# One hybrid layer on eight cores: the order of ScalarE, GpSimd and SyncE around each block's merge, and a tile-by-tile output stage

## The diff under test

Six edits. (1) In the merge of NB and S0 to S2, ScalarE evacuates the first group's gates (eight tanh) before it squares the next block's tiles, and VectorE scales those tiles after the first group's gated products. (2) outward: squares, roots and residual sums run staggered by tile, on ScalarE, GpSimd and VectorE. (3) After S3, only the first of its four late tiles is turned before the FFN of S2; the others are turned at parts 3, 7 and 11 of that FFN, and S3's edge column waits for the first tile alone. (4) GpSimd calls `spread` after the block's norms, once a merge instead of twice, and in the prompts' attention four times instead of eight: of the 29 groups, 15 and not 20 are issued by the end of P0, 22 and not 29 by the end of P1, and the last seven fall in NB. (5) SyncE stores the accumulators of NB's attention (Nscr, on whose DMA the prompts' attention waits by `nmv`) before P0's new keys and values. (6) The prompts' own merge keeps its order, but for the spread.

```diff
@@ -240,6 +240,7 @@
     FFN_PARTS = (NFC + 2) * 4 + 9 * 5
     LATE = 6
     EARLY = 10
+    LATER = {3: 1, 7: 2, 11: 3}
 
     def parts(t):
         return FFN_PARTS + 2 + mix[t["m"] - 1]["nt"]
@@ -771,7 +772,8 @@
                 c = beat
                 if c < NFC:
                     if c == 0:
-                        normed()
+                        if not (tail and t is S2):
+                            normed()
                         if sample:
                             w.wait_ge("halo", t["f"] - 1)
                     if c % 2 == 0:
@@ -904,13 +906,14 @@
             projections(t, mix[m - 1] if m else None)
             attention(t)
             merge(t, mix[m + 1] if m + 1 < len(mix) else None)
-        for s in range(NT):
-            trans()
+        last = (6, 7, 0, 1, 2, 3, 4, 5)
+        trans()
         ticks["h2", S3["m"]] = w.at("tick")
         for t in (S2, S3):
             ticks["tail", t["f"]] = w.at("tick")
-            for _ in ffn(t, (6, 7, 0, 1, 2, 3, 4, 5)):
-                pass
+            for i, _ in enumerate(ffn(t, last)):
+                if t is S2 and i in LATER:
+                    trans(lambda *a: fbank(*a, banks=last))
 
 
     def act_program(e, sem):
@@ -1104,9 +1107,8 @@
 
         def merge(t, nxt):
             Tn, nt, m = t["T"], t["nt"], t["m"]
-            if nxt:
+            if t["kind"] == "p":
                 pre_stats("pre", nxt["m"], nxt["nt"])
-            if t["kind"] == "p":
                 for s in range(nxt["nt"]):
                     evac(hT, s, scA, 0, nxt["ci"], [norm_release(nxt["m"])])
                 return outward(t)
@@ -1122,6 +1124,8 @@
                         if k >= 4:
                             w.wait_ge("mT", k - 3)
                         e.activation(out=buf[:, blk, 0:Tn], in_=PB[psb[name, k]][:, 0:Tn], func=AF.Tanh, scale=0.5).then_inc(sem[name], 1)
+                if g == 0 and nxt:
+                    pre_stats("pre", nxt["m"], nxt["nt"])
                 if g == 1 and nxt:
                     for s in range(nxt["nt"]):
                         evac(hT, s, scA, 0, nxt["ci"], [norm_release(nxt["m"])])
@@ -1129,18 +1133,21 @@
 
         def outward(t):
             nt, m = t["nt"], t["m"]
-            for s in range(nt):
-                k = n("x1s")
-                for g in range(2):
-                    q = n("mo")
-                    w.wait_ge("p_mo", q + 1)
-                    if k >= 4:
-                        w.wait_ge("x1", k - 3)
-                    c = 64 + 8 * (k % 4)
-                    square(PB[psb["mo", q]], st[:, c + g:c + g + 1], "pss")
-            for s in range(nt):
-                w.wait_ge("x1", w.at("x1s") - nt + s + 1)
-                stats(("x1", m, s))
+            k0 = w.at("x1s")
+            for s in range(nt + 2):
+                if s < nt:
+                    k = n("x1s")
+                    for g in range(2):
+                        q = n("mo")
+                        w.wait_ge("p_mo", q + 1)
+                        if k >= 4:
+                            w.wait_ge("x1", k - 3)
+                        c = 64 + 8 * (k % 4)
+                        square(PB[psb["mo", q]], st[:, c + g:c + g + 1], "pss")
+                if 2 <= s:
+                    if s - 2 < nt:
+                        w.wait_ge("x1", k0 + s - 1)
+                        stats(("x1", m, s - 2))
 
         def ffn(t):
             f0 = NFC * t["f"]
@@ -1240,11 +1247,11 @@
             projections(t, mix[m - 1] if m else None)
             attention(t)
             merge(t, mix[m + 1] if m + 1 < len(mix) else None)
-        for s in range(NT):
-            h2_evac(S3, s)
+        h2_evac(S3, 0)
         for t in (S2, S3):
-            for _ in ffn(t):
-                pass
+            for i, _ in enumerate(ffn(t)):
+                if t is S2 and i in LATER:
+                    h2_evac(S3, LATER[i])
 
 
     def dve_program(e, sem):
@@ -1622,7 +1628,7 @@
                 gated_a(t, g, tga)
                 gated_b(t, g, tga, tgb)
                 if g == 0 and nxt:
-                    for s in range(2, nxt["nt"]):
+                    for s in range(nxt["nt"]):
                         normed(("pre", nxt["m"], s))
                     for s in range(nxt["nt"]):
                         evac(hT, s, scA, 0, nxt["ci"], [norm_release(nxt["m"])])
@@ -1653,21 +1659,25 @@
             nt, m = t["nt"], t["m"]
             w.wait_ge("mT", w.at("mb"))
             w.wait_ge("gl", 16 * t["ci"])
-            for s in range(nt):
-                for g in range(2):
-                    q = n("mo")
-                    w.wait_ge("pss", q + 1)
-                    e.tensor_tensor(out=tgs[:, s, g * 512:(g + 1) * 512], in0=PB[psb["mo", q]], in1=GM[:, g * 512:(g + 1) * 512],
-                                    op=ALU.mult).then_inc(sem["mog"], 1)
-            for s in range(nt):
-                k = n("x1s")
-                slot, use = xuse["x1", m, s]
-                w.wait_ge("prs", k + 1)
-                w.wait_ge("xld%d" % slot, 16 * (use + 1))
-                w.wait_ge("mog", w.at("mo") - 2 * (nt - 1 - s))
-                c = 64 + 8 * (k % 4)
-                e.scalar_tensor_tensor(out=xb[slot][:], in0=tgs[:, s, :], scalar=st[:, c + 3:c + 4], in1=xb[slot][:], op0=ALU.mult,
-                                       op1=ALU.add).then_inc(sem["x1"], 1)
+            q0 = w.at("mo")
+            for s in range(nt + 1):
+                if s < nt:
+                    for g in range(2):
+                        q = n("mo")
+                        w.wait_ge("pss", q + 1)
+                        e.tensor_tensor(out=tgs[:, s, g * 512:(g + 1) * 512], in0=PB[psb["mo", q]], in1=GM[:, g * 512:(g + 1) * 512],
+                                        op=ALU.mult).then_inc(sem["mog"], 1)
+                if s:
+                    k = n("x1s")
+                    slot, use = xuse["x1", m, s - 1]
+                    w.wait_ge("prs", k + 1)
+                    w.wait_ge("xld%d" % slot, 16 * (use + 1))
+                    w.wait_ge("mog", q0 + 2 * s)
+                    c = 64 + 8 * (k % 4)
+                    e.scalar_tensor_tensor(out=xb[slot][:], in0=tgs[:, s - 1, :], scalar=st[:, c + 3:c + 4], in1=xb[slot][:], op0=ALU.mult,
+                                           op1=ALU.add).then_inc(sem["x1"], 1)
+                if t is S3 and 2 <= s < 4:
+                    normed(("x1", m, s - 2))
 
         def ffn(t):
             f = t["f"]
@@ -1833,13 +1843,11 @@
             projections(t, mix[m - 1] if m else None)
             attention(t)
             merge(t, mix[m + 1] if m + 1 < len(mix) else None)
-        normed(("x1", 6, 0))
-        normed(("x1", 6, 1))
-        for s in range(NT):
-            late_norm(S3, s)
+        late_norm(S3, 0)
         for t in (S2, S3):
-            for _ in ffn(t):
-                pass
+            for i, _ in enumerate(ffn(t)):
+                if t is S2 and i in LATER:
+                    late_norm(S3, LATER[i])
 
 
     def pool_program(e, sem):
@@ -1909,7 +1917,7 @@
 
             if t["kind"] == "p":
                 return
-            u = uend["h2", t["m"]]
+            u = uend["h2", t["m"]] - (NT - 1 if t is S3 else 0)
             w.wait_ge("xTd", (u + 1) // 2)
             w.wait_ge("xTa", u // 2)
             if t["kind"] == "nb":
@@ -1960,7 +1968,7 @@
                         if F >= 4:
                             w.wait_ge("bo", F - 3)
                         root(st[:, c + 3:c + 4], st[:, c + 4:c + 5], 128, EPS, "frs")
-                    if x // nst % 2 == 0:
+                    if x // nst % 4 == 0:
                         spread()
                 if f:
                     while done < due(t, i):
@@ -1979,15 +1987,17 @@
         def merge(t, nxt):
             if nxt:
                 norms(nxt["nt"])
+            nt = t["nt"]
+            for s in range(nt + 2):
+                if s < nt:
+                    k = n("x1s")
+                    w.wait_ge("pss", 2 * k + 2)
+                    if k >= 4:
+                        w.wait_ge("x1", k - 3)
+                    root2(64 + 8 * (k % 4), D, EPS, "prs")
+                if 2 <= s < nt + 2:
+                    norms(1)
             spread()
-            for s in range(t["nt"]):
-                k = n("x1s")
-                w.wait_ge("pss", 2 * k + 2)
-                if k >= 4:
-                    w.wait_ge("x1", k - 3)
-                root2(64 + 8 * (k % 4), D, EPS, "prs")
-            spread()
-            norms(t["nt"])
 
         def ffn(t):
             f = t["f"]
@@ -2191,6 +2201,10 @@
                 w.wait_ge("av", t["a0"])
             moves(kT, T, "kmv")
             weights(ticks["in", 5, m])
+            if m == 0:
+                w.wait_ge("nd", 2)
+                for h in range(NH):
+                    e.dma_start(out=Nscr[h], in_=nacc[4 * h:4 * h + 4, h, 0:128]).then_inc(sem["nmv"], 16)
             for g in range(2):
                 for s in range(4):
```

(3 more changed lines are left out.)

## The computation

```python
def trunk_layer(x, cond, ctx_k, ctx_v, rope, p, lam_init):
    mod = jax.nn.silu(cond) @ p["w_ada"] + p["b_ada"]
    sh1, sc1, g1, sh2, sc2, g2 = jnp.split(mod[:, None, :], 6, axis=-1)
    h = rmsnorm(x, p["g_pre_mix"]) * (1 + sc1) + sh1
    mix, k_own, v_own = token_mixers(h, ctx_k, ctx_v, rope, p, lam_init)
    x = x + g1 * rmsnorm(mix, p["g_post_mix"])
    h = rmsnorm(x, p["g_pre_ffn"]) * (1 + sc2) + sh2
    x = x + g2 * rmsnorm(conv_ffn(h, p), p["g_post_ffn"])
    return x, k_own, v_own

# token_mixers: gated chunk MLP (branch A) and differential attention (branch B), then
#   merged = sigmoid(gate_a) * (A @ w_a) + sigmoid(gate_b) * (B @ w_b); return merged @ w_o
# conv_ffn: a, g = split(h @ w_up); depthwise conv of width 3 along the tokens on a; (gelu(a) * g) @ w_down
```

## Baseline

| | |
|---|---|
| time, median of 3 runs | 3116.88 us (3114.8 to 3117.54) |
| the profiled execution's own time, and its span | 3123.49 us, 3121.6 us (slowest core; the eight: 3093.7 to 3121.6) |
| busy: PE, ACT, DVE, POOL | 2707.9 (87%), 1793.6 (57%), 1402.8 (45%), 537.1 (17%) us |
| DMA engines busy, 40 slices in tenths | 9999899999952242552332462232254234235453 |
| granted TensorE clock, 40 slices in tenths | 9898999989789999999999999999999999998999 |
| chain that ended last, by engine | PE 65%, issue 8%, DMA 7%, DVE 6%, ACT 5%, SyncE's queue 4%, POOL 3% |
| weight conversions, the largest kind | Wscr<-w_up x22, 512 KB each, median 52.5 us from issue to landing |

### Profiler output for the unedited kernel

One profiled execution on the slowest core, in us unless ns is written; L12 is line 12 of the kernel. 1 busy time (PEld: TensorE's weight loads), 2 busy tenths in 40 slices (PEclk: granted clock), 3 DMA queues, 4 the chain that ended last, 5 costly groups with the idle time before them and its releaser, 6 DMA issues.

```text
span 3121.6 us, 67788 instructions; the slowest of 8 cores (3093.7 to 3121.6 us)
## 1 busy us (share of the span) xinstructions
PE 2707.9 (87%) x23626; PEld 1501.6 (48%) x23626; DVE 1402.8 (45%) x3401; ACT 1793.6 (57%) x2632; POOL 537.1 (17%) x1082
## 2 busy tenths in 40 slices
PE   2797997878379999898999997999988899996998
PEld 1343543334245556445555544555644555553443
DVE  2465534536345551254552254554225555233654
ACT  2333424334248887537888736888744888763222
POOL 3333313213120000120010121001002111001111
PEclk9898999989789999999999999999999999998999
DMA  9999899999952242552332462232254234235453
GB/s 192 195 204 214 160 238 191 206 206 191 254 184 93 96 140 90 170 179 84 107 124 97 142 227 90 95 113 100 100 203 172 69 106 140 93 108 179 152 200 114
DMA packets 183980, 469.99 MB, mean 151 GB/s; under 512 B 18488, under 2 KB 103256, under 8 KB 159840
## 3 DMA queue, kind: packets, MB, share of 16 engines
q1 hardware_dynamic: 120176, 415.85, 42.0%
q0 software_dynamic: 63472, 49.81, 13.3%
HBM read 447.09 MB, written 88.77 MB: 172 GB/s over the span
## 4 chain that ended last, share of the span: by engine, by line
PE 65%; issue 8%; DMA 7%; DVE 6%; ACT 5%; SPq 4%; POOL 3%; another core or an unknown queue 1%; DVEq 0%; ACTq 0%; POOLq 0%
PE B L693 15%; PE B L765 10%; PE S L677 9%; PE S L382 6%; PE B L382 6%; PE B L839 5%; PE S L388 4%; PE B L388 3%; ACT pTf L1053 3%; DMA xb<-xs 2%; PE S L765 2%; DMA h2f<-w_ada 1%; POOL st L1854 1%; PE S L821 1%; SPq L2139 1%
## 5 line engine op out<-in xcount | busy, mean ns | idle before, releaser
L1053 ACT ACTIVATE pTf<-S 128x1024 bf16<-128x1024 f32 x1184 | 1146.4, 1024 | 183.0 <-PE S L677 181.1
L693 PE MATMUL B<-KV,pTf 128*128 128x129 bf16 x9216 | 634.7, 222 | 0.9 <-DVE ovt L1556 0.5
L693 PEld LDWEIGHTS B<-KV,pTf 128*128 128x128 bf16 x9216 | 534.5, 98 | 125.2 <-issue 125.2
L765 PE MATMUL B<-h2f,ring 128*128 128x512 bf16 x1760 | 442.2, 381 | 23.0 <-DVE z L1698 21.5
L677 PE MATMUL S<-qT,KV 64*128 64x256 bf16 x4608 | 381.2, 275 | 77.3 <-ACT pTf L1053 70.3
L1852 POOL TENSOR_SCALAR st<-st 128x1 f32<-128x1 f32 x348 | 91.0, 262 | 1457.8 <-DVE ovt L1479 1130.0
L677 PEld LDWEIGHTS S<-qT,KV 64*128 64x128 bf16 x4608 | 163.6, 94 | 354.8 <-issue 330.5
L765 PEld LDWEIGHTS B<-h2f,ring 128*128 128x128 bf16 x1760 | 158.1, 98 | 155.7 <-issue 25.7
L382 PE MATMUL B<-hT,ring 128*128 128x512 bf16 (+1 forms) x1000 | 222.7, 376 | 1.1 <-DVE bT L1503 1.1
L1854 POOL TENSOR_TENSOR st<-st,mhalf 128x1 f32<-128x1 f32 x348 | 211.0, 606 | 51.6 <-POOL st L1852 0.2
L382 PE MATMUL S<-hT,ring 128*128 128x512 bf16 (+1 forms) x888 | 194.9, 377 | 9.7 <-ACT hT L957 6.8
(11 more groups left out here) (243 smaller groups left out, 3262.3 us busy)
## 6 DMA issues: line engine op xcount, KB each, us to landing
ring<-Wscr SPq DMA_DIRECT2D x180, 1024.0 KB, 6.5
KV<-Vscr SPq DMA_DIRECT2D x96, 390.0 KB, 4.1
KV<-Kscr SPq DMA_DIRECT2D x96, 384.0 KB, 3.2
xb<-xs SPq DMA_DIRECT2D x66, 512.0 KB, 10.3
X1scr<-xb SPq DMA_DIRECT2D x24, 512.0 KB, 9.2
xb<-X1scr SPq DMA_DIRECT2D x24, 512.0 KB, 6.1
Wscr<-w_up POOLq DMA_DIRECT2D x22, 512.0 KB, 52.5
Vscr<-KV SPq DMA_DIRECT2D x9, 1040.0 KB, 21.7
```

Of the source, the lines that this page charges most:

```text
L693: j = e.matmul(out=PB[4 + s][:, mm * 129:(mm + 1) * 129], lhsT=pT[(a0 + i) % 4][:, mm, kt * Tq + s * 128:kt * Tq + s * 128 + 128], rhs=V, ...
L765: i = e.matmul(out=out, lhsT=wv[:, kc, col * 128:(col + 1) * 128], rhs=src[:, kc], start=(kc == 0), stop=(kc == 7))
L1053: e.activation(out=pT[x % 4][:, :, 0:2 * Tq], in_=S[x % 2][:, :].rearrange("p (m c) -> p m c", m=2)[:, :, 0:2 * Tq], func=AF.Exp, scale=0. ...
```

## Forecast, written ahead of the run

TensorE, busy for 87% of the span with unchanged work, bounds the kernel, so only its idle time can go: 22 + 8 + 11 + 12 + 6 = 59 us, less 20, net 39 us, so 3078 us (3052 to 3104 in 8 of 10 cases).

## Measured

Change in run time: -0.84%.

The changed kernel took 0.9916 of the time before (95% interval 0.989 to 0.9942): 26 us less of 3117 us, where 39 us were forecast. Its profiled execution took 3094.02 us, with a span of 3092.1 us on the slowest core, core 4. Rows of before are from core 7. Some executions of each kernel ran with the cores of one die at a lower granted clock and took longer: the ratios leave them out, and where a profiled execution was one of them, its stages are given for cores 0 to 3, the other die.

The account below looks back on a forecast made before the run.

Parts of the forecast that it names:

- The tanh ahead of the squares: Merges of S0, S1 and S2: TensorE's waits for a bank that ScalarE's tanh frees late go, about 22 us gained.
- In NB the same edit: NB's merge: only the merge's products move ahead of the late load that the transposes need, some 8 us gained.
- The early store of Nscr: P0's attention: the early store takes most of TensorE's 11.8 us stop, 11 us gained.
- The norms ahead of GpSimd's conversion: Behind P0's outward stage: GpSimd's conversion held the chain for 26.5 us, TensorE idle for 15; norms first gain 12 us.
- The late tiles among the FFN: At the end: the first tile's load stays in front, three tiles leave the path, 6 us gained.
- The moved conversions: In and just ahead of NB's stage: seven conversions lengthen the load of S0's tiles and keys, 20 us lost.
- its case for a slower kernel: NB: conversions fill GpSimd's queue, delay roots, halve key and weight loads; 65 us and more lost, 3125 us; slower 0.05.

## Review

### Why the prediction had the sign right and the size too large

**The main cause.** By the stages of the median core the change gains 52 us and gives 22 us back around NB (the block of 128 neighbouring tokens), because it moves seven weight conversions there. The direct evidence is the changed kernel with no conversion issued in NB and all seven put into S0's projections and attention. It took 0.979 of the time before (0.9723 to 0.9856), where the change as made took 0.9916 (0.989 to 0.9942), and from P1's last scores to S0's first it needed 161.0 us instead of 192.2 (170.1 before). So the conversions cost 31 us in NB. Issued ahead of NB instead, eight in each prompt attention as before, they cost about as much elsewhere: 0.9922 of the time before. Two things make up the 31 us:

- GpSimd's queue, 10 us net. GpSimd stood still for 25 to 31 us, by core, inside four conversions, and the two roots that NB waits for were behind them in its program; TensorE waited 30 to 36 us. With the roots issued first, that wait was 5.9 us and NB's turn came 27 us earlier, but S0's first scores came only 9 us earlier, as the loads of the next item ended nearly as late.
- The load on the DMA engines, the other 21 us (182.0 to 161.0 us). From the first transposition behind NB's roots to S0's first scores conversions took 48 to 56% of the DMA engines' time, by core, with the change, 17 to 19% with none issued in NB, 2 to 8% before. The median weight load took 16.9 us with the change and 10.2 with none in NB, a move into qT 11.0 and 2.3 us. With four of the seven moved behind NB, GpSimd had no stop and the share was 38 to 41%, but on cores 0 to 3 the stretch was still 178.0 us (191.7 on them with the change, 159.5 with none in NB). Which of the three left in NB and the two in S0's projections carry that cost wasn't separated.

The Trainium skill, "DMA: Bandwidth & Descriptors", section "Issuing engines are not separate DMA queues", says that DMAs started by any engine run on the same 16 DMA engines and interleave. The trace agrees: SyncE's weight loads, each of 1 MB, took 16.9 us where GpSimd's conversions had 43.0% of the engines' time (780 to 900 us), and 10.2 us where they had 16.5% (760 to 865 us, none issued in NB).

Step by step:

- *The tanh ahead of the squares gives 22 us in the merges of S0, S1 and S2.* Right: 10.2 + 3.6 + 9.4 = 23.2 us with the whole change, and 20.3 us with this edit alone (cores 0 to 3). Those merges' stops were real idle time of TensorE, and nothing stood right behind them.
- *In NB the same edit gives 8 us.* Too high: alone it gave 2.7 us (cores 0 to 3). The wait of 20 to 31 us (by core) for the tanh became one of 22 to 31 us for weights. The trace shows that SyncE issues the keys, S0's tiles and then the weights in one order, so the weights were as late as the tiles that ScalarE had waited for. The prediction asked what comes after the wait, but named only the tiles.
- *The early store of Nscr gives 11 us in P0's attention.* Right: 57.5 to 45.3 us. The kernel with the tanh edit alone stayed at 58.0 us, and with the whole change but eight conversions again in each prompt attention it was 46.2 us, so it is neither the tanh nor the fewer conversions there.
- *The norms ahead of GpSimd's conversion give 12 us behind P0.* Right in size: 145.8 to 133.4 us. But it isn't the order alone. With eight conversions again in each prompt attention, and the order as changed, GpSimd stopped for 35 to 38 us, by core, and 6.6 of the 12.4 us were lost.
- *The late tiles among the FFN give 6 us.* Wrong: 0.5 us. With all four tiles turned ahead of the FFN again the end took 2.7 us more, so the turning gives that much, and the staggered output stage in front takes 2.2 us back. Both sizes are near what the same code varies by (339 to 342 us). The trace of the changed kernel shows how: TensorE ended the first tile's transposition at 2835.6 us, but VectorE, busy with the other tiles' products, sums and norms, took it up only at 2839.3 us.
- *The moved conversions cost 20 us.* This is the term that failed most: 31 us, by the kernel that issues none in NB. The prediction put only slower loads into its sum, and left GpSimd's stop, which it had read as 26.5 us behind P0, to its case for a slower kernel, which it priced at 65 us. That mechanism came true, with a stop of 25 to 31 us, and so did slower weight loads; together they cost 31 and not 65 us, since the stop and the loads run at the same time. The gains were sized well as a sum: with none issued in NB the median core gained 64.6 us, 8.3 of them ahead of P0's first scores where the code is the same, so 56 us where 59 were forecast. It is luck in part: 9 of them came from P1's last scores to S0's first, where the tanh was to give 8 and gave 3; the rest of those 9 is not separated.
- Not forecast: 4.7 us less ahead of P0's first scores and 2.8 us less in P1's attention. Six kernels with the same code up to P0's first scores came there at 476.6 to 483.4 us, so most of the 4.7 us can be the difference of two runs. The 2.8 us come from two cores whose attention fell from 56 and 59 us to 48; on these GpSimd had stopped for 8 and 12 us in that attention before. The other six gained nothing there.

In sum the forecast was 39 us; NB came 10 us worse than forecast (22 lost, 12 forecast) and the end 5.5 us, the rest partly made up for it. The gain measured on the slowest core was 26 us, and 30.3 us on the median core.

### What to carry to other kernels

A wait that ends late hides the next one: before a stop is booked as a gain, list everything that the waiting engine needs next and when each of it lands, the weights too. Work taken out of one stage is put into another; read the rows of the stage it goes to first, above all the queue that it goes through (GpSimd's stop here held up everything behind it in its program) and the share that the DMA engines have left there. The cheap place here was behind NB, in S0's projections and attention, and neither ahead of NB nor in it. When two costs overlap, undoing one shows little (9 us of a 27 us delay here), and undoing both shows the sum.

### What the runs showed that was not expected

GpSimd's stop in a conversion came with its backlog and not with a place in the program: 15 to 34 us by core behind P0 with eight conversions in P0's attention, none there with four, 25 to 31 us in NB with seven in short order, 0.2 us with three. The number alone doesn't set its length: eight in P0's attention gave 35 to 38 us in the kernel with the norms ahead of the conversions, and the seven in NB 18 to 25 us with the roots first. While it lasts, small operations of the engine that take 0.2 to 0.6 us stand behind it.
